# Splitting the fourth unit in every second chunk of the second expert table, and joining the two halves of a top-16 choice

**Profiler page.** One profiled execution on the slowest core, in us unless ns is written; L12 is line 12 of the kernel. 1 busy time (PEld: TensorE's weight loads), 2 busy tenths in 40 slices (PEclk: granted clock), 3 DMA queues, 4 the chain that ended last, 5 costly groups with the idle time before them and its releaser, 6 DMA issues.

```text
span 2966.1 us, 34909 instructions
## 1 busy us (share of the span) xinstructions
PE 2861.4 (96%) x12704; PEld 2303.8 (78%) x12704; DVE 2116.3 (71%) x3009; ACT 713.0 (24%) x1016; POOL 1762.0 (59%) x1029
## 2 busy tenths in 40 slices
PE   7999999999899999999999999999999999999996
PEld 6888777878767788888788888888876676777764
DVE  6005764431268888888788888888849999889787
ACT  1003320010022232222222223232232323232321
POOL 5666654546404366888888888888626454345520
PEclk9999999999999999999999999999999999999998
DMA  5222264242229999999999999999989999999994
GB/s 222 85 99 91 100 233 142 84 148 107 85 83 385 361 348 318 358 343 350 327 335 336 351 339 350 353 355 349 368 335 372 413 415 414 415 413 410 412 414 203
DMA packets 199732, 861.70 MB, mean 291 GB/s; under 512 B 56784, under 2 KB 86608, under 8 KB 106704
## 3 DMA queue, kind: packets, MB, share of 16 engines
q0 software_dynamic: 96256, 402.90, 36.8%
q1 hardware_dynamic: 64368, 400.58, 35.4%
q10 hardware_dynamic: 39008, 57.03, 5.3%
HBM read 809.97 MB, written 50.46 MB: 290 GB/s over the span
## 4 chain that ended last, share of the span: by engine, by line
PE 53%; POOL 19%; issue 14%; DVE 6%; DMA 3%; DVEq 2%; ACTq 2%; ACT 1%; SPq 0%; POOLq 0%
POOL gate_d L728 12%; PE psum L1605 6%; PE psum L1607 5%; PE psum L1608 5%; PE psum L1609 5%; PE psum L1378 3%; PE psum L1380 3%; PE psum L1379 3%; PE psum L1358 3%; PE psum L1359 3%; PE psum L1360 3%; POOL ring L708 3%; POOL rows L708 2%; PE psum L1514 2%; ACTq L517 2%
## 5 line engine op out<-in xcount | busy, mean ns | idle before, releaser
L728 POOL DMA_INDIRECT gate_d<-work x256 | 563.1, 2200 | 79.6 <-issue 77.7
L1570 PE MATMUL psum<-src_high,hi 128*128 128x384 f32 x1536 | 526.5, 343 | 19.6 <-DVE lo L1021 19.1
L1571 PE MATMUL psum<-src_low,hi 128*128 128x384 f32 x1536 | 515.4, 336 | 0.0
L1572 PE MATMUL psum<-src_high,lo 128*128 128x384 f32 x1536 | 515.2, 335 | 0.0
L551 ACT ACTIVATE hi<-ring 128x1024 fp32r<-128x1024 f32 x230 | 230.1, 1025 | 832.9 <-PE psum L1572 507.8
L1563 PE MATMUL psum<-big,ring 128*128 128x384 f32 x1024 | 335.4, 486 | 0.0
L693 POOL TENSOR_SCALAR w_high<-ring 128x1024 fp32r<-128x1024 f32 x128 | 138.0, 1078 | 323.4 <-PE psum L1360 169.2
L708 POOL DMA_INDIRECT ring<-peer_v,work x128 | 178.2, 1392 | 253.2 <-DVE vg L1177 169.1
L695 POOL TENSOR_TENSOR w_low<-ring,w_high 128x1024 fp32r<-128x1024 f32 x128 | 315.3, 2463 | 18.8 <-issue 0.2
L1570 PEld LDWEIGHTS psum<-src_high,hi 128*128 128x128 f32 x1536 | 289.7, 189 | 30.3 <-DVE lo L1021 21.0
L1021 DVE TENSOR_TENSOR lo<-ring,hi 128x1024 fp32r<-128x1024 f32 x230 | 272.9, 1189 | 56.1 <-ACT hi L551 42.3
(11 more groups left out here) (273 smaller groups left out, 5495.8 us busy)
## 6 DMA issues: line engine op xcount, KB each, us to landing
ring<-u_units SPq DMA_DIRECT2D x128, 1024.0 KB, 7.2
ring<-peer_v SPq DMA_DIRECT2D x86, 1024.0 KB, 13.7
ring<-w_units SPq DMA_DIRECT2D x79, 1024.0 KB, 4.8
work<-peer_v SPq DMA_DIRECT2D x21, 1024.0 KB, 13.6
big<-peer_v SPq DMA_DIRECT2D x21, 1024.0 KB, 13.5
gate_d<-big ACTq DMA_DIRECT2D x16, 1024.0 KB, 14.0
products<-mid ACTq DMA_DIRECT2D x32, 512.0 KB, 9.3
big<-gate_d SPq DMA_DIRECT2D x24, 512.0 KB, 11.7
```

Of the source, the lines that this page charges most:

```text
L728: pool.indirect_dma_start(gate_d, bass.IndirectOffsetOnAxis(st_s[side][:, j:j + 1], 0), val_s[side][:, j:j + 1], None, compute_op=ALU.add) ...
L1570: pe.matmul(dst, wh, src_high[:, kt, P:SEQ], start=(kt == 0), stop=False)
L1571: pe.matmul(dst, wh, src_low[:, kt, P:SEQ], start=False, stop=False)
L1572: mm = pe.matmul(dst, wl, src_high[:, kt, P:SEQ], start=False, stop=False)
```

**Timings so far.**

- time, median of 3 runs: 2971.08 us (2967.38 to 2973.77)
- the profiled execution's own time: 2967.88 us
- its span: 2966.1 us
- TensorE busy: 2861.4 us, 96%
- VectorE busy: 2116.3 us, 71%
- ScalarE busy: 713.0 us, 24%
- GpSimd busy: 1762.0 us, 59%
- data moved: 861.70 MB, mean 291 GB/s
- first table's stage: TensorE idle before line 1570, put down to VectorE's `lo`: 19.1 us
- second table's stage, 2300 to 2900 us: VectorE's longest waits, for ScalarE's `hi`: 36.7 us, 10 times
- the same stretch: ScalarE's longest waits for loads, `ring<-peer_v` into `hi`: 134.4 us, 25 times

**Computes.**

```python
q = (xb @ w_pq).reshape(PEER_TOKEN_BLOCK, PEER_HEADS, 2, PEER_HALF)
s1 = jnp.einsum('thd,hnd->thn', q[:, :, 0], sub_keys[:, 0])
s2 = jnp.einsum('thd,hnd->thn', q[:, :, 1], sub_keys[:, 1])
v1, i1 = lax.top_k(s1, K)
v2, i2 = lax.top_k(s2, K)
cand = (v1[..., :, None] + v2[..., None, :]).reshape(PEER_TOKEN_BLOCK, PEER_HEADS, K * K)
vs, ci = lax.top_k(cand, K)
e1 = jnp.take_along_axis(i1, ci // K, axis=-1)
e2 = jnp.take_along_axis(i2, ci % K, axis=-1)
expert = e1 * N_KEYS + e2
gates = jax.nn.softmax(vs.astype(jnp.float32), axis=-1)
u = peer_u[expert]
act = jax.nn.gelu(jnp.einsum('thkd,td->thk', u, xb))
return jnp.einsum('thk,thkd->td', gates * act, peer_v[expert])
```

**Modification.** A chunk is whole if its number is even and at least 2: 15 of the 32. In a whole chunk the fourth unit is split like the others (halves 6 and 7), with its high parts in `hi4[2]` and `hi4[3]`, its weights are split too (1024 columns of `ab` in place of 768), and TensorE makes 24 fp32r products for it in place of 8 float32 ones. The waits of ScalarE that guard `hi4[2]` and `hi4[3]` become tighter there. In a top-16 choice the two conversions, the two comparisons, the two multiplications and the two sums for the key halves become one operation each, of double length; two further conversions become one.

```diff
+def whole(c):
+
+    return c >= 2 and c % 2 == 0
+
+
+def split_v(c, e):
+
+    return split_count(CHUNKS + c, min(e, 6)) + 2 * sum(whole(n) for n in range(c)) + (e - 6 if e > 6 and whole(c) else 0)
...
         def v_high(c, e):
 
-            return hi_mid[:, e - 4, :] if e >= 4 and c >= 1 else hi4[:, e % 4, :]
+            return hi_mid[:, e - 4, :] if e in (4, 5) and c >= 1 else hi4[:, e % 4, :]
...
-                act.activation(ab_high[n][:, 0:768], ab_raw[n][0][:, 0:768], ACT.Copy).then_inc(ab_high_done, 1)
+                used = 1024 if whole(c) else 768
+                act.activation(ab_high[n][:, 0:used], ab_raw[n][0][:, 0:used], ACT.Copy).then_inc(ab_high_done, 1)
...
                 elif c == 1 and e == 4:
                     act.wait_ge(p_stored, 32 * CHUNKS)
+                elif e >= 6 or (c >= 2 and e in (2, 3) and whole(c - 1)):
+                    act.wait_ge(halves_done, H_V + 8 * c + e - 3)
                 elif c >= 2 or e < 4:
                     act.wait_ge(halves_done, H_V + 8 * c + e - 7)
...
-                    if k % 8 < 6:
+                    if k % 8 < (8 if whole(4 * h + k // 8 + 1) else 6):
                         high_v(4 * h + k // 8 + 1, k % 8)
...
-                    dve.tensor_copy(i1f, i1)
-                    dve.tensor_copy(i2f, i2)
+                    dve.tensor_copy(topk[:, 80:112], topk[:, 32:64].bitcast(U32))
...
-                    dve.tensor_copy(c1f, c1)
-                    dve.tensor_copy(c2f, c2)
+                    dve.tensor_copy(c12f, topk[:, 128:160].bitcast(U32))
...
-                    dve.tensor_tensor(pick1, over_j(c1f), over_k(iota[:, :]), ALU.is_equal)
-                    dve.tensor_tensor(pick2, over_j(c2f), over_k(iota[:, :]), ALU.is_equal)
-                    dve.drain()
-                    dve.tensor_tensor(pick1, pick1, over_k(i1f), ALU.mult)
-                    dve.tensor_tensor(pick2, pick2, over_k(i2f), ALU.mult)
+                    both = pick.rearrange("p (k j) -> p k j", j=K)
+                    dve.tensor_tensor(both, c12f.rearrange("p (k a) -> p k a", a=1).broadcast_to([P, 2 * K, K]),
+                                      iota[:, :].rearrange("p (a j) -> p a j", a=1).broadcast_to([P, 2 * K, K]),
+                                      ALU.is_equal)
+                    dve.drain()
+                    each = pick.rearrange("p (s k j) -> p s k j", s=2, j=K)
+                    dve.tensor_tensor(each, each, topk[:, 80:112].rearrange("p (s a j) -> p s a j", s=2, a=1
+                                                                            ).broadcast_to([P, 2, K, K]), ALU.mult)
...
-                    dve.tensor_reduce(e1, pick1, AX.X, ALU.add)
-                    dve.tensor_reduce(e2, pick2, AX.X, ALU.add)
+                    dve.tensor_reduce(topk[:, 192:224], pick.rearrange("p (k j) -> p k j", j=K), AX.X, ALU.add)
...
-                dve.tensor_tensor(ab_low[n][:, 0:768], ab_raw[n][0][:, 0:768], ab_high[n][:, 0:768].bitcast(F32),
+                used = 1024 if whole(c) else 768
+                dve.tensor_tensor(ab_low[n][:, 0:used], ab_raw[n][0][:, 0:used], ab_high[n][:, 0:used].bitcast(F32),
                                   ALU.subtract).then_inc(ab_ready, 1)
...
-                    if k % 8 < 6:
+                    if k % 8 < (8 if whole(4 * h + k // 8 + 1) else 6):
                         low_v(4 * h + k // 8 + 1, k % 8)
...
-                        if m < 3:
-                            pe.wait_ge(halves_split, H_STREAM + split_count(CHUNKS + c, 2 * m + half) + 1)
+                        if m < 3 or whole(c):
+                            pe.wait_ge(halves_split, H_STREAM + split_v(c, 2 * m + half) + 1)
...
-                                if m == 3:
+                                if m == 3 and not whole(c):
                                     v = raw[:, half * HALF + part * COLS:half * HALF + (part + 1) * COLS]
                                     mm = pe.matmul(dst, ab_raw[n][0][:, at:at + P], v, start=False, stop=end)
                                     continue
                                 pe.matmul(dst, ab_high[n][:, at:at + P], vh, start=begin, stop=False)
                                 pe.matmul(dst, ab_high[n][:, at:at + P], vl, start=False, stop=False)
                                 mm = pe.matmul(dst, ab_low[n][:, at:at + P], vh, start=False, stop=end)
```

More of the change, by code:

```diff
@@ L225, in choosing @@
         def choosing(flat):
-            return (flat[:, 512:768], flat[:, 768:1024], flat[:, 1024:1280],
-                    flat[:, 1280:1536].rearrange("p (k j) -> p k j", j=K),
-                    flat[:, 1536:1792].rearrange("p (k j) -> p k j", j=K))
+            return flat[:, 512:768], flat[:, 768:1024], flat[:, 1024:1280], flat[:, 1280:1792]
         spare = work[:, 2 * D:2 * D + 2 * BANK]
@@ L257, in build @@
         c1f, c2f, e1, e2 = (topk[:, 160 + 16 * n:176 + 16 * n] for n in range(4))
+        c12f = topk[:, 160:192]
         less, expo = topk[:, 224:240], topk[:, 240:256]
@@ L1057, in choose @@
                 cp = late_cp if late_stage else s_cp[par]
-                s_low, cand, cand_low, pick1, pick2 = choosing(late if late_stage else temps)
+                s_low, cand, cand_low, pick = choosing(late if late_stage else temps)
                 halves = ((v1, i1, cp[:, 0:NKEYS], s_low[:, 0:NKEYS]),
@@ L1284, in low_v @@
                 u, half = 4 * c + e // 2, e % 2
-                dve.wait_ge(hi_done, split_count(CHUNKS + c, e) + 1)
+                dve.wait_ge(hi_done, split_v(c, e) + 1)
                 dve.tensor_tensor(v_low[u % V_PLACES][:, half, :], v_raw[u % V_PLACES][:, half * HALF:(half + 1) * HALF],
@@ L1596, in chunk_outputs @@
                         for part in range(2):
-                            vh = v_high(c, (2 * m + half) % 6)[:, part * COLS:(part + 1) * COLS]
+                            vh = v_high(c, 2 * m + half)[:, part * COLS:(part + 1) * COLS]
                             vl = low[:, half, part * COLS:(part + 1) * COLS]
```

**Predicted.** The prediction took TensorE to set the pace of the second table's stage, with VectorE having just enough room. Its terms, 21.4 - 6 - 3 + 2, gave about 14 us off: 2957 us, range 2944 to 2968.

**After the run.** About level: a run takes 0.38% less time than it did.

| | before | after |
|---|---|---|
| time, median of 20 runs each | 2971.39 us (2958.81 to 2979.95) | 2961.15 us (2947.12 to 2971.97) |
| ratio, with its 95% interval | | 0.9962 (0.9949 to 0.9975) |
| span of the profiled execution | 2966.1 us | 2961.3 us |
| second table's stage: first start, end | 2190.13, 2940.52 us | 2191.44, 2933.62 us |
| its length | 750.4 us | 742.2 us |

The kernel is 0.38% faster, between 7 and 15 us by the interval. The stage is read from TensorE's timeline: its first product of the second table, and the start of the last float32 unit with the 7.03 us that its row shows. It is 8.2 us shorter. Where it begins differs by more than that from trace to trace: in the nine traces of this study, one of each kernel, it lies between 2183.2 and 2202.4 us, so the effects of parts of the change are compared by the length of the stage, and not by the span.

What follows compares the result with a forecast made beforehand.

Steps and rivals of the forecast that it cites:

- 1.43 us for each of 15 units, 21.4 in all, if the operands are ready: Second table's stage, TensorE: splitting a float32 unit of 6.87 us saves 1.43 us, fifteen times, 21.4 us in all.
- VectorE has room in the middle of the stage: Middle of second table's stage: with 2.7 us added, VectorE needs about 43.6 us per chunk pair where TensorE needs 45.0.
- 3 us lost by the tighter reuse of two places: Two high places in second table's stage: three halves, some 8 us, remain for copy and subtraction; 3 us taken off.
- 6 us lost where the first choices fall: Between 2300 and 2400 us: VectorE is already 96.9% busy, so 6 us are taken off the gain there.
- 2 us from the joined choices in the first table's stage: First table's stage: joining choices shortens VectorE operations of 0.42 us by a little each, given 2 us of gain.
- The rival: Whole chunks: DMA engines give no more, or VectorE pays 2.7 us fifteen times; near 2985 us; slower held at 0.09.

**Why the prediction was right, and where its sum was off.**

The prediction said 2957 us, 14 us off, and the kernel took 2961.15, 10 us off. The main cause of the gain is the one that it named: TensorE sets the pace of the second table's stage, and a split fourth unit occupies it for less time than a float32 one. Measured, two chunks take 44.96 us in place of 46.40, and the kernel with the split alone has a stage of 743.3 us against 750.4 before and 742.2 with the whole change. With only the joined choices it is 749.2 us. The whole kernels' times do not separate the two parts: with the split alone the ratio is 5.0 us lower, with the joined choices alone 8.6, and the intervals overlap.

- **1.43 us for each of 15 units, 21.4 in all, if the operands are ready.** Right in size: 1.44 us for every undisturbed pair. With the six choices that VectorE makes in that stage left out, and the load of the gelu products cut to an eighth, the stage took 728.1 us, 22.3 less than before. All pairs but one then took 44.96 us, so nothing else stands in the way of the others.
- **VectorE has room in the middle of the stage: 43.6 us of work in a pair of 45.0.** This is the step that failed. The amount was right: 87.26 us of work in the two pairs from 2425.98 to 2517.27, 43.6 in each on average. But the small gaps between VectorE's operations, 1.1 us a pair, were put at nothing, and of the 89.92 us that TensorE needs for two pairs only 0.4 were left. The choices fall in the first half of VectorE's order for each four chunks, so that pair has no time to spare: it takes 46.33 us. Four such pairs lose 5.7 us in all to low parts that come late.
- **3 us lost by the tighter reuse of two places.** About right in size, but not harmless beside a full VectorE: it waits 1.79 us in a cycle for a high part that had to wait for TensorE. With places of their own for the two added halves this was 0.73 us, and three of those four pairs took 1.0 to 1.1 us less. The fourth and the last ones took longer, and the stage was no shorter, 743.7 us.
- **6 us lost where the first choices fall.** Nearly right: the first three pairs lose 13.4 us in place of 6.1, which is 7.3 more. With chunks 2, 4, 6 and 8 not split, the first four pairs took 192.7 us against 193.2: there the splits together are worth nothing that shows.
- **2 us from the joined choices in the first table's stage.** Not settled. TensorE's waits for VectorE in it were 18.8 us after and 19.1 before in the profiled executions, and that stage's end moves by up to 19 us between traces of one kernel or another.
- **The rival: the DMA engines give no more, or VectorE falls behind at every whole chunk, and the kernel ends near 2985 us.** The price does not follow from its terms, as fifteen times 2.7 us would be 40.5. VectorE fell behind in the first three pairs and in every second one while choices ran, and not at every whole chunk. On the DMA engines it was right about a limit and wrong about its place. They move 412 GB/s both before and after (2240 to 2900 us), and VectorE runs out first: when its choices were left out alone, loads of 1 MB went from 13.4 to 18.8 us and the stage won 2.5 us. With only the loads cut, by 448 KB a chunk, it won 1.3 us, hardly more than two traces differ by; with both, 14.1 us. So the gain stops short since two limits lie right behind TensorE, VectorE's work first and the DMA engines next to it.

In the stage the sum was 21.4 - 6 - 3 = 12.4 us, and 21.6 - 7.3 - 6.0 = 8.3 were won, the 6.0 being the 5.7 above and 0.3 in the last pair. That the whole time is off by 10 us, and not by 8, is within its interval of 7 to 15 us; no trace shows a gain outside the stage, so the last 2 us of agreement may be luck.

The Trainium skill, "FP8 and Floating Point Precision", section "TensorE Precision Notes", states that a true float32 product takes four passes through the array. The trace agrees in time, though it has two records for each float32 product: 6.87 us for eight products is 0.859 us each, 3.8 times the 0.227 us of an fp32r one. So three fp32r products, 0.68 us, cost less than one float32 product.

**What to carry to other kernels.**

When the bounding engine is shortened, work out for the new pace how much of every other engine's time is left, in the stretch and the phase of the cycle where its work is densest, and with the gaps between its operations counted: here 87.3 us of work and 2.2 us of gaps left 0.4 of 89.9 us, and one wait of 1.8 us was too much. When relieving one suspect gives little, relieve the next one together with it before either is cleared: 1.3 and 2.5 us alone were 14.1 us together. Work should be added to a side engine where it has room; of the 15 splits, the four in the first chunks together brought nothing that shows.

**What the hardware showed that I had not expected.**

- The DMA engines moved as much before the change already as where they set the limit, though nothing that mattered waited for them then: 412 GB/s at a share of 1.01 from 2240 to 2900 us, and 410 to 414 in the other kernels with full loads. The share does not tell it, as it stayed at 1.00 with the cut loads, at 397 and 402 GB/s. Nor does the time of a 1 MB load by itself: 14.3 us before, between 11.0 and 18.8 in the kernels with full loads, 8.8 and 9.4 with 448 KB a chunk left out; with the split alone it was 11.0 and the stage still 743.3 us. What showed the limit is that, with VectorE's choices in that stage left out, this cut took the stage from 739.7 to 728.1 us. The Trainium skill, "DMA: Bandwidth & Descriptors", section "Where 436 GB/s comes from", gives a ceiling of 435 GB/s for the fabric, and about 358 as the HBM limit of a core, which is half of a stack's 716 and binds in loads from HBM. This kernel, on one core, moved 412, more than the latter and 5% less than the former; the measurement decides.
- Joining two operations of 256 elements into one of 512 saved less than half of one: 0.68 us in place of 0.42 + 0.42. The Trainium skill, "VectorE: DVE Perf Modes", section "The TRN2 errata — SBUF-src ops pay a fixed extra latency per instruction", speaks of a fixed cost for each instruction, and the trace agrees: 2 x 0.42 - 0.68 = 0.16 us.
